# A hybrid RWKV-7, sparse-attention and expert layer: value products of four heads at once, and the gated output inside the next pair's features stage

## The diff under test

In attention the value products no longer run head by head. The turned probabilities of the four heads of a step are stored side by side, V (64 columns) is the stationary operand, and the 512 probability columns of four heads stream past it; the products of a step are issued in four parts during the next step's heads. The result stands with head width on the partitions, so ACT copies it out, TensorE turns it (four turns a step), and DVE combines the four heads with three wide operations. `pT` grows fourfold, `oN` has three buffers, and unused parts of `yT` serve as scratch.

In RWKV the gated output of pairs 0 to 2 moves into the features stage of the next pair: its small products stand before the features products, its DVE chain before the decay scan, its turn before the last projection. The last pair keeps the separate stage.

```diff
--- before.py
+++ after.py
-        pT = sb("a_pT", [P, 2, 11, P])
+        pT = sb("a_pT", [P, 2, 11, 4, P])
...
+        oT = T["yT"][:, 0, 0:BANK]
+        og = T["yT"][:, 0, BANK:S].rearrange("p (a b c) -> p a b c", b=2, c=HD)
...
-            def values(u, kind):
-
-                i, kv, g = heads[u]
-                if kind == "s":
-                    if u:
-
-                        pe.wait_ge(q["a_pod"], u)
-                    pe.wait_ge(q["a_te"], group_base[u] + len(banks_of(i)))
+            def values(s, part):
+
+                i, kv = steps[s]
                 flat = [x for grp in banks_of(i) for x in grp]
-                V, dst = (N["vs"], 0) if kind == "s" else (N["vw"], HD)
-                mine = [(c, j) for c, (k, j, _) in enumerate(flat) if k == kind]
-                for m, (c, j) in enumerate(mine):
-                    last = nc.tensor.matmul(PO[:, dst:dst + HD], pT[:, u % 2, c, :], V[:, j, kv * HD:(kv + 1) * HD],
-                                            start=(m == 0), stop=(m == len(mine) - 1))
-                if kind == "w":
+                if part == 0 and s:
+                    pe.wait_ge(q["a_ov"], s)
+                for c in range(len(flat) * part // 4, len(flat) * (part + 1) // 4):
+                    kind, j, _ = flat[c]
+                    pe.wait_ge(q["a_te"], group_base[4 * s + 3] + c // 4 + 1)
+                    mine = [x for x, (k, _, _) in enumerate(flat) if k == kind]
+                    V, half = (N["vs"], slice(0, HD)) if kind == "s" else (N["vw"], slice(HD, P))
+                    last = nc.tensor.matmul(PO[half, :], V[:, j, kv * HD:(kv + 1) * HD], pT[:, s % 2, c, :, :],
+                                            start=(c == mine[0]), stop=(c == mine[-1]))
+                if part == 3:
                     last.then_inc(q["a_po"], 1)
+
+            def turn_values(s):
+
+                pe.wait_ge(q["a_ov"], s + 1)
+                pe.wait_ge(q["a_cte"], min(s + 3, len(steps)))
+                if s:
+                    pe.wait_ge(q["a_pod"], s)
+                if s >= 2:
+                    pe.wait_ge(q["a_oNe"], (4 * s - 5) // 8 + 1)
+                for g in range(4):
+                    last = nc.tensor.transpose(POc[:, g * P:(g + 1) * P], T["yT"][:, 0, g * P:(g + 1) * P], T["ident"][:, :])
+                last.then_inc(q["a_oq"], 1)
 
...
-            for u in range(-2, len(heads)):
+            for u in range(-2, len(heads) + 4):
+                s, g = u // 4, u % 4
+                more = 0 <= u and s + 1 < len(steps)
                 if u + 2 < len(heads):
                     scores(u + 2)
-                if u >= 0 and u % 4 == 0 and u // 4 + 1 < len(steps):
-                    cmp_scores(u // 4 + 1)
+                if g == 0 and more:
+                    cmp_scores(s + 1)
                 groups = len(banks_of(heads[u + 1][0])) if 0 <= u + 1 < len(heads) else 0
                 for n in range(min(2, groups)):
                     turn(u + 1, n)
-                if u >= 0:
-                    i, kv, g = heads[u]
-                    s = u // 4
-                    more = s + 1 < len(steps)
-                    if g == 2 and more:
-                        cmp_turn(s + 1)
-                    values(u, "s")
+                if g == 2 and more:
+                    cmp_turn(s + 1)
+                if 3 <= u < len(heads) + 3:
+                    values((u - 3) // 4, (u - 3) % 4)
                 for n in range(2, groups):
                     turn(u + 1, n)
-                if u >= 0:
-                    if g == 3 and more:
-                        cmp_out(s + 1)
-                    values(u, "w")
-                    if g == 0 and kv == 0 and i:
-                        turn_out(i - 1)
+                if g == 3 and more:
+                    cmp_out(s + 1)
+                if g == 3 and s >= 1:
+                    turn_values(s - 1)
+                if u % 8 == 4 and u >= 12:
+                    turn_out((u - 12) // 8)
             turn_out(NT - 1)
 
...
-                    nc.scalar.activation(pT[:, u % 2, 4 * n:4 * n + len(grp), :],
+                    nc.scalar.activation(pT[:, u // 4 % 2, 4 * n:4 * n + len(grp), g, :],
...
+            def values_evac(s):
+                act.wait_ge(q["a_po"], s + 1)
+                if s:
+                    act.wait_ge(q["a_oq"], s)
+                nc.scalar.activation(oT, PO[:, :], ACT.Copy).then_inc(q["a_ov"], 1)
...
-            def combine(u):
-                i, kv, g = heads[u]
-                h = 4 * kv + g
-                b = u % 3
-                o = oN[:, i % 2, h, :]
-                dve.wait_ge(q["a_e"], 2 * u + 2)
-                link(nc.vector.reciprocal(rd[:, b, :], dn[:, b, :]))
-                link(nc.vector.tensor_tensor(gsc[:, b, :], rd[:, b, :], N["gates"][:, i, 3 * h + 1:3 * h + 3], ALU.mult))
-                dve.wait_ge(q["a_po"], u + 1)
-                link(nc.vector.scalar_tensor_tensor(out=o, in0=PO[:, 0:HD], scalar=gsc[:, b, 0:1], in1=o,
-                                                    op0=ALU.mult, op1=ALU.add))
-                nc.vector.scalar_tensor_tensor(out=o, in0=PO[:, HD:2 * HD], scalar=gsc[:, b, 1:2], in1=o,
-                                               op0=ALU.mult, op1=ALU.add).then_inc(q["a_pod"], 1)
-                dve.wait_ge(q["a_pod"], u + 1)
+            def combine(s):
+                i, kv = steps[s]
+                o = oN[:, i % 3, 4 * kv:4 * kv + 4, :]
+                gates = N["gates"][:, i, 12 * kv:12 * kv + 12].rearrange("p (a b) -> p a b", b=3)[:, :, 1:3]
+                dve.wait_ge(q["a_e"], 8 * s + 8)
+                link(nc.vector.reciprocal(rd[:, :, :], dn[:, s % 4, :, :]))
+                link(nc.vector.tensor_tensor(gsc[:, :, :], rd[:, :, :], gates, ALU.mult))
+                dve.wait_ge(q["a_oq"], s + 1)
+                nc.vector.tensor_tensor(og, POc[:, :].rearrange("p (a b c) -> p a b c", b=2, c=HD),
+                                        gsc[:, :, :, None].broadcast_to([P, 4, 2, HD]), ALU.mult).then_inc(q["a_pod"], 1)
+                dve.wait_ge(q["a_pod"], s + 1)
+                link(nc.vector.tensor_tensor(o, og[:, :, 0, :], o, ALU.add))
+                link(nc.vector.tensor_tensor(o, og[:, :, 1, :], o, ALU.add))
 
...
 
+            if p:
+                for i in range(NT):
+                    last = nc.tensor.matmul(PX[:, 2, 0, 2 * i:2 * i + 2], F["bonus"][:, i * P:(i + 1) * P],
+                                            R["blockones"][:, 0:P:CH], start=True, stop=True)
+                last.then_inc(q["b"], 1)
             for n in range(2):
                 nc.tensor.matmul(PX[:, 0, n, :], R["w2a2"][0:64, ch], R["hwa"][0:64, n * BANK:(n + 1) * BANK], start=True, stop=True)
             for n in range(2):
                 last = nc.tensor.matmul(PX[:, 1, n, :], R["w2a2"][64:P, ch], R["hwa"][64:P, n * BANK:(n + 1) * BANK],
                                         start=True, stop=True)
             last.then_inc(q["za"], 1)
+            if p:
+                for i in range(NT):
+                    last = nc.tensor.matmul(PX[:, 3, i // 4, (i % 4) * P:(i % 4 + 1) * P], R["hg"][:, i * P:(i + 1) * P],
+                                            R["g2"][:, before], start=True, stop=True)
+                last.then_inc(q["g"], 1)
+                pe.wait_ge(q["bo"], 1)
             pe.wait_ge(q["ld"], 48)
             for j, bank in ((1, 2), (0, 3), (2, 0)):
+                if bank == 3 and p:
+                    pe.wait_ge(q["ge"], 1)
                 if bank == 0:
                     pe.wait_ge(q["sga"], 1)
+                    if p:
+                        pe.wait_ge(q["ev"], 1)
+                        pe.wait_ge(q["yd"], 1)
+                        for i in range(NT):
+                            last = nc.tensor.transpose(PX[:, 2, i // 4, (i % 4) * P:(i % 4 + 1) * P],
+                                                       F["y"][:, i, :, :].rearrange("p a b -> p (a b)"), T["ident"][:, :])
+                        last.then_inc(q["yt"], 1)
                 for n in range(2):
                     for k in range(DC):
...
+                act.wait_ge(q["g"], 1)
+                nc.scalar.activation(gs[:, :, :].rearrange("p a b -> p (a b)"), wide(3), ACT.Copy).then_inc(q["ge"], 1)
+                act.wait_ge(q["vs"], 1)
+                nc.scalar.activation(var[:, :, :], var[:, :, :], ACT.Sqrt).then_inc(q["vq"], 1)
             act.wait_ge(q["z"], 1)
             evac(0, 1, 2)
...
+            if p:
+                act.wait_ge(q["yt"], 1)
+                nc.scalar.activation(T["yT"][:, p - 1, :], wide(2), ACT.Copy)
 
             for n in range(2):
...
+            if p:
+                Y = F["y"][:, :, :, :].rearrange("p a b c -> p (a b) c")
+                flat = F["y"][:, :, :, :].rearrange("p a b c -> p a (b c)")
+                G16 = lambda t: t.rearrange("p a b -> p (a b)")[:, :, None].broadcast_to([P, 2 * NT, CH])
```

(116 more changed lines are left out.)

## What the kernel has to compute

```python
xn = rmsnorm(x, ln1_g); proj = xn @ w_in          # columns of RWKV (r, k, v) and of attention
# RWKV-7, 8 heads of 64: after the recurrent scan gives y
y = (y - mean(y)) * rsqrt(var(y) + LNX_EPS) * lnx_g + lnx_b       # mean, var over a head's 64
y = (y + sum(r * k * r_k) * v) * (sigmoid(xg @ g1) @ g2)          # bonus, then the gate
# attention, 8 query heads, 2 kv heads (4 query heads each), head width 64
o = gate0 * o_cmp + gate1 * (softmax(q k_s + sel_mask) @ v_s) + gate2 * (softmax(q k_w + win_mask) @ v_w)
x = x + concat(y, o) @ w_out
x = x + moe_ffn(rmsnorm(x, ln2_g))                # top 4 of 32 experts
```

## The kernel as it stood

| what | number |
|---|---|
| time, median of 3 runs | 3668.92 us (3636.87 to 3685.48) |
| profiled execution's own time | 3683.4 us |
| its span | 3681.6 us |
| mean granted TensorE clock of the span | 0.873 of 2.4 GHz |
| TensorE matmuls (PE) busy | 3310.2 us, 90% |
| TensorE weight loads (PEld) busy | 2786.5 us, 76% |
| VectorE busy | 1706.1 us, 46% |
| ScalarE busy | 696.5 us, 19% |
| attention, first value product to last combine | 293.5 to 830.4 us |

### Its profile

The page is one execution under the profiler, slowest core; times in us unless marked ns, Lnnn a source line. Parts: engine busy times, 40 slices in busy tenths (PEclk is TensorE's granted clock), DMA queues, the critical chain, the costliest instruction groups (busy, mean ns, idle before and its releaser), DMA issues. The chain is left out here.

```text
span 3681.6 us, 56044 instructions
## 1 busy us (share of the span) xinstructions
PE 3310.2 (90%) x21393; PEld 2786.5 (76%) x21394; DVE 1706.1 (46%) x4060; ACT 696.5 (19%) x1476; POOL 342.5 (9%) x467
## 2 busy tenths in 40 slices
PE   7958999998888888798976999999999999999996
PEld 4547777773674747566446999999999999999985
DVE  3416555541545455455474444444444444434321
ACT  2113333331222222221121111111111111111000
POOL 0000000000110202011121000000011011110100
PEclk9975555568988889798987999999999999999998
DMA  2020000001000000000717999999899998888751
GB/s 109 0 55 4 1 1 1 1 1 48 1 1 18 1 18 1 18 1 1 256 46 227 299 297 302 301 295 304 281 287 294 297 305 274 280 261 262 234 156 28
DMA packets 389407, 512.34 MB, mean 139 GB/s; under 512 B 20472, under 2 KB 300696, under 8 KB 389272
## 3 DMA queue, kind: packets, MB, share of 16 engines
q1 hardware_dynamic: 368984, 441.21, 36.4%
q0 software_dynamic: 18848, 64.53, 6.7%
q10 hardware_dynamic: 1440, 4.74, 0.3%
HBM read 472.39 MB, written 38.04 MB: 139 GB/s over the span
## 5 line engine op out<-in xcount | busy, mean ns | idle before, releaser
L517 PE MATMUL x_PU<-x_hT,w 128*128 128x128 f32 (+5 forms) x8192 | 1018.4, 288 | 38.7 <-issue 38.7
L517 PEld LDWEIGHTS x_PU<-x_hT,w 128*128 128x128 f32 x8192 | 1004.8, 193 | 53.3 <-issue 46.3
L550 PE MATMUL x_PY<-x_act_T,x_w 128*128 128x128 f32 (+5 forms) x4096 | 519.4, 285 | 0.0
L550 PEld LDWEIGHTS x_PY<-x_act_T,x_w 128*128 128x128 f32 x4096 | 502.7, 191 | 3.1
L658 DVE TENSOR_SCALAR x_glu<-x_PU,x_bias 128x256 f32<-128x256 f32 x256 | 123.8, 484 | 529.2 <-PE x_PU L517 529.2
L630 ACT ACTIVATE x_sig<-x_glu 128x256 f32<-128x256 f32 x256 | 106.7, 417 | 1326.9 <-DVE x_glu L658 1326.9
L675 DVE TENSOR_SCALAR x_yT<-x_PY,x_bias 128x256 f32<-128x256 f32 x256 | 112.1, 480 | 382.1 <-PE x_PY L550 382.1
L731 POOL DMA_INDIRECT out_rows<-x_ysb,x_idx_out x54 | 86.9, 1609 | 1409.3 <-DVE x_ysb L687 1285.2
L1651 PE MATMUL f_PX<-xnT,f_W 128*128 128x512 f32 x384 | 176.2, 620 | 17.8 <-DMA f_W<-in_w_in 17.8
L1651 PEld LDWEIGHTS f_PX<-xnT,f_W 128*128 128x128 f32 x384 | 75.9, 199 | 119.7 <-issue 96.3
L921 PE MATMUL p_PP<-w_nsa,xnT 128*128 128x512 f32 (+1 forms) x384 | 141.7, 529 | 3.0 <-ACT gates L962 1.5
(11 more groups left out here) (904 smaller groups left out, 4394.3 us busy)
## 6 DMA issues: line engine op xcount, KB each, us to landing
w<-in_moe_w SPq DMA_DIRECT2D x256, 1024.0 KB, 7.7
x_w<-in_moe_w SPq DMA_DIRECT2D x64, 2048.0 KB, 7.7
f_W<-in_w_in SPq DMA_DIRECT2D x12, 512.0 KB
w_nsa<-in_w_in SPq DMA_DIRECT2D x8, 652.0 KB, 13.6
yT<-in_x SPq DMA_DIRECT2D x8, 512.0 KB, 6.6
c_W<-in_nsa_cmp_w SPq DMA_DIRECT2D x2, 2048.0 KB
wout<-in_w_out SPq DMA_DIRECT2D x8, 512.0 KB, 13.6
x<-in_x ACTq DMA_DIRECT2D x8, 512.0 KB
```

The costliest lines, as they stand in the source:

```text
L517: last = nc.tensor.matmul(PU[:, c % 4, side, 0:N], w1[c // 2][:, k, side, (c % 2) * P:(c % 2 + 1) * P], hT[:, k, 0:N], start=(k == 0), sto ...
L550: last = nc.tensor.matmul(PY[:, pair % 2, c % 2, 0:N], w2[c // 4][:, k, (c % 4) * P:(c % 4 + 1) * P], act_T[:, k, 0:N], start=(k == 0), st ...
```

## On the chip

The kernel now needs 4.8% less time.

The changed kernel takes 3492.5 us, median of 4 runs (3486.9 to 3497.1). The kernel before, timed beside it, takes 3677.2 us (3636.9 to 3689.5). The ratio is 0.9515, 95% interval 0.9438 to 0.9593: faster by about 5%. The profiled execution took 3497.1 us.

What follows compares the result with a forecast made beforehand. It took TensorE to set attention's pace, at a granted clock of 0.50. From 3669 us it subtracted 160 for attention's clock and 45 for the gated output, giving 3464, say 3465 us, range 3400 to 3600.

Steps and rivals of the forecast that it cites:

- The claim that at an unchanged clock the new value products give nothing: Attention: 228 records of 512 columns take 198 us at the lower clock, against 193 us for the old 912 records.
- The claim that the clock rises for most, not all, of the stage, which saves 160 us: Attention: dense 128-row streams lift TensorE's clock to the upper level for most of the stage, saving 160 us.
- The stage at the upper level: Attention wholly at 2.4 GHz: near 100 us values, 190 the rest, 15 to 25 waits, some 310 to 330 instead of 538.
- the 190: Attention at 2.4 GHz: 190 us for everything except the value products and the waits.
- The claim that the gated output saves 3 x 15 = 45 us, as most of its work hides in the next features stage: RWKV: three of four gated stages of about 18 us go, each giving back about 3 us, saving 45 us.
- the overlap: RWKV features stage: most gated work hides while TensorE waits for weights until 9 us in and DVE for its first input.
- The other side,: Attention's clock stays at 0.50, extra turns and waits add 40 us or more, gated part saves 25: near 3685 us.

Runs made afterwards that it cites:

- run 542: Not a run label but a duration: attention in the kernel before, with nothing changed, took 542 us at a mean granted clock of 0.56.

## Afterwards

### Why the prediction was right in direction and size, and where its terms were off

The main cause of the result is TensorE's clock in attention. The stage used to run 542 us at a mean granted clock of 0.56, mostly at the 1.2 GHz level, with TensorE busy 533.6 us of it; it now runs 390 us at 0.91, mostly at the 2.4 GHz level, busy 358.7 us. What shows that this is the clock and not the fewer instructions: the kernel before with two useless 384-column products added to every head took 3571.4 us against 3630.3 us for the kernel without them (3602.8 us by its ten shorter runs of 18), its attention at a clock of 0.96 for 426 us, of which 82 us went to the added products, counted from start to start.

**The claim that at an unchanged clock the new value products give nothing.** Right. The old form (912 records of 64 columns, each behind a load of 128) is busy 119.3 us in the kernel with added products, whose clock is 0.96, the new form (228 records of 512 columns) 119.0 us at 0.91; four old records take 0.43 us at the upper level, one new record the same. At the lower level the new form is no cheaper either. The changed kernel has it in the first 50 us of attention, two records from 330.27 to 332.17 us, 0.95 us each:

```profile
330.27 1.97 PE L1280 MATMUL a_PO<-a_pT,vs 128*64 128x512 f32 x2
332.17 1.22 PE L1250 MATMUL a_PSel<-kT,qrT 64*128 64x256 f32 x2
```

In the kernel before, twelve old records take from 605.86 to 608.31 us, 0.82 us for four:

```profile
605.86 2.66 PE L1279 MATMUL a_PO<-vs,a_pT 128*128 128x64 f32 x12
608.31 0.42 PE L1264 MATMUL a_PT<-ident,a_S 128*128 128x128 f32 x1
```

What the new form changes is what TensorE does with the time: columns stream instead of loads. With the probabilities made stationary again, the turns of the values gone with that, and the rest left as changed, the clock in attention was 0.66 and the kernel took 3573.6 us, 81 us more (62 us by its five shorter runs of ten); with V stationary but only 128 columns an instruction it was 0.86 and 3500.1 us. So 74 of the 81 us (54 of the 62) hang on which operand stands still, and 8 on how many columns each instruction has. The schedule by step has a part too: with the old operands in it attention took 480 us, not 542; why its clock rose in more stretches is open.

**The claim that the clock rises for most, not all, of the stage, which saves 160 us.** The direction is right and the size near: 152 us between the two profiled executions. That is in part luck, as two errors, told in the next paragraph, nearly cancel. The worth also depends on the execution of the kernel before: with the attention change alone the kernel took 3527.5 us, 103 us below the median of the kernel before beside it and 75 us below that of its ten shorter runs. The first 50 us of attention stay at 0.50 with TensorE busy 46 us; these are the query tiles with the fewest keys, where each head streams least. That this is the reason is likely and not shown by itself; with the two useless products in every head the same 50 us read 0.86. Windows of the trace read 0.50, 1.00, or a mean in between where a stretch contains both (before, 0.77 in 534 to 540 us between 0.50 and 1.00). The Trainium skill, in "TensorE: Matmul & The Clock Gate", section "What's actually happening", says that the clock has just these two levels and that a gate sets them by how busy the engine has been; the traces agree with the two levels. The point of the case is that "busy" in a profile row was no sign of the upper level: before, TensorE read 19.94 busy of 20 us and stayed at 0.50.

**The stage at the upper level was sized too short.** The forecast put all of it at 310 to 330 us if it ran at 2.4 GHz throughout: near 100 for the values, 190 for the rest, 15 to 25 of waits. Measured were 390 us, 50 of them at the lower level and 340 at 0.93 to 0.97. The values were right: 228 records at 0.43 us are 98 us. The term that failed is the 190. Taking those 98 us and 11 us for the new turns from the 358.7 us in which TensorE is busy leaves 250 us; the lower level in the first 50 us accounts for about 23 us of it (half of 46), so that some 227 us stand where 190 were forecast. This is an estimate, as the busy times of groups overlap. The scores went from 212.1 to 136.5 us (all their groups), the turns from 109.9 to 76.3, so neither was halved. The median record of a turn lasted 421 ns before and 273 ns after, but records overlap: from start to start a turn took 0.22 us before (eight from 503.10 to 504.86 us) and 0.13 us after (eight from 606.57 to 607.59 us). How much of the missing time lies between groups was not measured. The waits were set too low as well: TensorE was idle 31 us (390 - 358.7). At the upper level a head's turns come due before its exponentials, and the weight loads of the turns waited 43 us for ACT, against 9 us before. All at the upper level the stage would have taken about 367 us (390 - 23), 47 us above the forecast's 320; but the forecast allowed 58 us (538 - 160 - 320) for stretches at the lower level, which cost 23. So its 378 us came within 12 us of the 390.

**The claim that the gated output saves 3 x 15 = 45 us, as most of its work hides in the next features stage.** Too much: 35.0 us, by the attention change without and with it (3527.5 and 3492.5 us) and by the traces, where the stretch from the first projection product of the first features stage to the output projection shrank from 849.3 to 814.3 us. A pair's gated stage took about 18 us, which was right; what was given back was put at 3 us a pair and is 6 to 8. From the chunks of one pair to those of the next it took 98.1, 96.0 and 96.1 us before, and takes 86.1 us each time now, within 0.1; 3 us more came from the chunks stages and the rest of that stretch. The features stage of the second pair, in the timeline of TensorE:

```profile
940.56 3.54 PE L1664 MATMUL f_PX<-rw_blockones,rw_bonus 128*128 128x2 f32 x16 [1.41 <-PEq L35]
...
950.45 20.77 PE L1694 MATMUL f_PX<-xnT,f_W 128*128 128x512 f32 x48
974.84 3.75 PE L1701 MATMUL f_PX<-f_tmp,rw_blockones 128*128 128x512 f32 x4 [3.61 <-ACT f_tmp L1734]
...
1004.00 0.38 PE L1880 MATMUL k1a_X<-ident,rw_be 128*128 128x128 f32 x1 [3.07 <-PEq L35]
```

of DVE:

```profile
940.81 1.22 DVE L1760 TENSOR_REDUCE f_mean<-rw_y 128x16 f32<-128x1024 f32 x1
...
956.04 0.25 DVE L1772 RECIPROCAL f_var<-f_var 128x16 f32<-128x16 f32 x1 [8.48 <-ACT f_var L1730]
...
962.51 3.02 DVE L1787 TENSOR_TENSOR_SCAN f_cum<-f_dec,f_zero 128x64 f32<-128x64 f32 x16
965.55 6.55 DVE L1790 RECIPROCAL f_icum<-f_cum 128x1024 f32<-128x1024 f32 x1
...
972.23 1.28 DVE L1796 SCALAR_TENSOR_TENSOR f_mix<-f_raw,rw_cols_sb,f_mix 128x1024 f32<-128x1024 f32 x1
```

and of ACT:

```profile
955.72 0.22 ACT L1730 ACTIVATE f_var<-f_var 128x16 f32<-128x16 f32 x1
...
965.38 1.11 ACT L1724 ACTIVATE f_mix<-f_PX,rw_omcols 128x1024 f32<-128x1024 f32 x1
```

The small bonus products stand ahead of everything (3.5 us). The square root that DVE needs is queued on ACT behind the decay's four passes, the copy of the gate and two table loads of 1.28 us, so the gated chain stops for 8.48 us in its middle and only then lets the scan and the 6.55 us reciprocal go. The mixing of k starts at 972.23 us, though ACT had its input ready at 966.5; TensorE waits 3.61 us for it. Before, DVE waited for ACT at both places, and k was mixed the moment ACT was done:

```profile
1121.10 3.02 DVE L1712 TENSOR_TENSOR_SCAN f_cum<-f_dec,f_zero 128x64 f32<-128x64 f32 x16 [8.21 <-ACT f_dec L1674]
...
1140.54 1.28 DVE L1721 SCALAR_TENSOR_TENSOR f_mix<-f_raw,rw_cols_sb,f_mix 128x1024 f32<-128x1024 f32 x1 [9.62 <-ACT f_mix L1681]
```

The prediction had counted on DVE's idle time ahead of the scan (8.21 us) and not on what stands in ACT's queue: the step that failed is the overlap. That the place of the square root is the reason is read from the trace; no run moved it.

**Sum.** 3669 - 160 - 45 = 3464 was forecast and 3492.5 us measured, 28 us above: 10 us from the gated part, 8 us from the clock's part, and the last 10 from the profiled executions that these are read from: the one of the kernel before, 3683.4 us, was 14 us longer than the 3669 us that the sum began with, and the one of the changed kernel 5 us longer than its median. That baseline deserves a word: the kernel before takes anything from 3586 to 3689 us, as its clock in attention happens to rise or not, while the four runs of the changed kernel lie within 10 us. The profiled execution of the kernel before was near the long end; against its median of 3630 us over 18 later runs the change is worth 138 us, not 185; and 3669 us was itself the median of only three runs.

**The other side,** that the clock stays at 0.50 and the extra turns and waits for the step's values make it 3685 us, did not come. The clock rose, and the turns that it named cost 11 us.

### What to carry to other kernels

Read the granted clock stage by stage before counting TensorE's work: here a stage that was 98% busy at 0.56 gave back 152 of 542 us when its clock rose, though its value products were no cheaper at a given clock. In such a stage try to put the operand with few columns in place and stream the one with many, so that loads stop taking the time of columns; adding a useless product and looking whether the stage gets shorter is a cheap test of it. When work is moved into another stage's idle time, follow it through every engine's queue, because a short step on a third engine (here, by the trace, one square root) can decide when the rest may run.

### What the runs showed of the hardware that was not expected

A kernel got faster by added work: 82 us of products that nobody reads (103 us as busy time) took it from a median of 3630.3 us (3602.8 us by its ten shorter runs) to 3571.4 us. Without them, the clock in attention rose only in stretches (0.83 in 530 to 550 us, 0.93 in 790 to 810 us, 0.50 in most of the rest of the profiled execution), and the kernel's time scattered by 95 us over 18 runs; with them it scattered by 24 us. What tipped it up in those few stretches is not settled.

Both forms of the value products, 912 records of 64 columns with four times the loads or 228 records of 512 columns, are busy the same 119 us on TensorE where its clock is high (means of 0.96 and 0.91).
